# Stage ends by columns, products moved behind the transposes, and a variance from ScalarE squares in a two-layer decoder trunk

## The edit

- At the end of each FFN the last units are taken unit by unit over both column halves of tile 0, then by column half of tile 1. The last product of ACC[1][1] is held back: it runs behind the first transposes of the next stage (`last_down`), in the pool mixer behind the first means. The pool's last map and w_o's last product are held back in the same way.
- In the products that read the new tile 0, two low matmuls are moved behind the second transposes (`part`, `lows`).
- w_o's products 6 and 7 for tile 0 run ahead of the last `values`; the low part of the last attention output is taken inside the next layer norm.
- ScalarE's splits wait for a slot's use in a finer count (-2 for 0), and some splits move one unit earlier.
- Norms 1 to 4 take the variance of tile 1, and norm 5 that of tile 0, from squares: the residual sum also gives the row sums, VectorE makes the mean, and ScalarE squares and sums (`squares`). The last norm interleaves the two tiles.

```diff
+SQUARED = {1: 1, 2: 1, 3: 1, 4: 1, 5: 0}
...
-                if i == 3:
-                    g_split(3, 0, halves=(0,))
-            g_split(3, 0, halves=(1,))
-            g_split(3, 1, halves=(0,))
+                if i in (3, 4):
+                    g_split(3, 0, halves=(i - 3,))
+            g_split(3, 1)
...
-                        after(act, g_used, G_QKV + (-1, 0, 0, 1, 3, 4)[u])
+                        after(act, g_used, G_QKV + (-1, -2, 0, 1, 3, 4)[u])
                     elif f == 0:
                         after(act, g_used, 0 if u < 4 else G - 1 + 4 * it)
                     else:
-                        after(act, g_used, G0[f] + (-1, 0, 0, 2)[u] if u < 4 else G - 1 + 4 * it)
+                        after(act, g_used, G0[f] + ((-1, -2, 0, 2) if f == 2 else (-1, 0, 0, 2))[u] if u < 4 else G - 1 + 4 * it)
...
+                if f in (1, 2) and u == UNITS - 2:
+                    g_split(*next_first(f, 1), halves=(0,))
                 if f < 3 and u == UNITS - 1:
-                    g_split(*next_first(f, 1))
+                    g_split(*next_first(f, 1), halves=(0, 1)[f > 0:])
...
+            def squares(n):
+
+                t = SQUARED[n]
+                act.wait_ge(mean_done, square_count(n))
+                act.activation(squares_out, xn[:, t, :], ACT.Square, bias=mv[:, t, 1:2], scale=1.0 / 32,
+                               accum_out=rstd[:, t, 0:1]).then_inc(var_done, 1)
...
-                    g_split(f, RAW_UNITS)
+                    g_split(f, RAW_UNITS, halves=(0,))
+                    squares(FFN_EVENT[f])
+                    g_split(f, RAW_UNITS, halves=(1,))
...
+                if i == 6:
+                    g_split(3, 0, halves=(1,))
...
-            g_split(3, 0, halves=(1,))
-            o_lo(len(TASKS) - 1)
             g_split(3, 1, halves=(0,))
+            return lambda: o_lo(len(TASKS) - 1)
...
-                link(dve.scalar_tensor_tensor(xn[:, t, HALVES[h]], ACC[t][h], coef, xn[:, t, HALVES[h]], ALU.mult, ALU.add))
-
-            def variance(n, t):
+                total = {"accum_out": sums[:, h:h + 1]} if SQUARED.get(n) == t else {}
+                link(dve.scalar_tensor_tensor(xn[:, t, HALVES[h]], ACC[t][h], coef, xn[:, t, HALVES[h]], ALU.mult, ALU.add, **total))
+
+            def mean(n, t):

                 for h in range(2):
                     residual_sum(n, t, h)
-                    last = dve.bn_stats(stats[:, h, :], xn[:, t, HALVES[h]])
-                    if h == 0:
-                        note(last)
-                link(last)
+                dve.tensor_scalar(mv[:, t, 1:2], sums[:, 0:1], sums[:, 1:2], -1.0 / (32 * D), ALU.add, ALU.mult).then_inc(mean_done, 1)
+                link(dve.tensor_scalar(mv[:, t, 0:1], sums[:, 0:1], sums[:, 1:2], 1.0 / D, ALU.add, ALU.mult))
+
+            def squared_variance(n, t):
+
+                dve.wait_ge(var_done, square_count(n))
+                dve.tensor_scalar(rstd[:, t, 0:1], rstd[:, t, 0:1], EPS / ALPHA ** 2, None, ALU.add).then_inc(stat_done, 1)
+
+            def half_stats(n, t, h):
+
+                residual_sum(n, t, h)
+                note(dve.bn_stats(stats[:, h, :], xn[:, t, HALVES[h]]))
+
+            def variance(n, t, last_low=None):
+
+                if last_low:
+                    last_low()
+                dve.wait_ge(order, count[0])
...
-            def layer_norm(n, between=None):
+            def layer_norm(n, between=None, last_low=None):

                 for t in range(TT):
-                    variance(n, t)
-                    if t == 1 and between:
+                    if SQUARED.get(n) == t:
+                        mean(n, t)
                         between()
+                        squared_variance(n, t)
+                    else:
+                        for h in range(2):
+                            half_stats(n, t, h)
+                        variance(n, t, last_low if t == 0 else None)
+                        if t == 1 and between:
+                            between()
                     centre(n, t)
                     scale(n, t)
+
+            def last_norm(n):
+
+                mean(n, 0)
+                centre(n, 0)
+                squared_variance(n, 0)
+                half_stats(n, 1, 0)
+                scale(n, 0)
+                half_stats(n, 1, 1)
+                variance(n, 1)
+                centre(n, 1)
+                scale(n, 1)
...
+        def pool_maps(pe, t, groups):
+
+            if t == 0:
+                pe.wait_ge(d_scaled, POOL_UNITS)
+            for g in groups:
+                if g % 2 == 0:
+                    pe.wait_ge(u_sb, 2 * t + g // 2 + 1)
+                for j in range(2):
+                    ins = pe.matmul(ACC[t][g // 2][:, (g % 2) * GC:(g % 2 + 1) * GC], uT[t][:, 2 * g + j, :],
+                                    pool_raw(j)[:, g * GC:(g + 1) * GC], start=j == 0, stop=j == 1)
+                if g % 2 == 1:
+                    ins.then_inc(acc_done, 1)
+
+        def pool_pe(pe, last_down):
...
             means(0, 0, 0, True, True)
+            last_down(0)
             means(1, 0, P, True, False)
-            maps(0)
+            pool_maps(pe, 0, range(4))
             means(1, 1, S, False, True)
-            maps(1)
-
-        def attention_pe(pe, three, down, transposes):
+            pool_maps(pe, 1, range(3))
...
             transposes(e, 0)
+            last_down(2)
             qkv(0, 0, 0, part=0, d_counted=True)
             qkv(0, 1, 0, part=0)
             qkv(0, 0, 0, part=1)
-            qkv(0, 1, 0, part=1).then_inc(qkv_done, 1)
+            qkv(0, 1, 0, part=1, lows=range(2))
             transposes(e, 1)
+            qkv(0, 1, 0, part=1, lows=range(2, 4)).then_inc(qkv_done, 1)
...
+                if i == 7:
+                    for h in range(2):
+                        for k in (6, 7):
+                            wo(k, (0,), hs=(h,))
                 values(i)
                 if i == 6:
                     wo(5, (0,))
+            wo(5, (1,))
             for h in range(2):
-                for k in (6, 7):
-                    wo(k, (0,), hs=(h,))
-            for h in range(2):
-                for k in range(5, 8):
+                for k in range(6, 8 - h):
                     wo(k, (1,), hs=(h,))
...
+                if t == 0 and part == 0:
                     pe.wait_ge(g_lo_done, 2 * (X0[f] + 2))
-                for k in range(KT):
+                for k in range(KT if part != 1 else 0):
                     if k % 4 == 0:
                         pe.wait_ge(x_hi_done, 4 * e + 2 * t + k // 4 + 1)
-                    pe.matmul(out_, xT_hi[:, k, tok], w_hi[:, :, :, k, :], start=k == 0, stop=False)
+                    ins = pe.matmul(out_, xT_hi[:, k, tok], w_hi[:, :, :, k, :], start=k == 0, stop=False)
+                    if f > 1 and t == 0 and k == 0:
+                        ins.then_inc(d_used, 1)
                     pe.matmul(out_, xT_hi[:, k, tok], w_lo[:, :, :, k, :], start=False, stop=False)
-                for k in range(KT):
+                for k in range((KT - 2) * (part == 1), KT - 2 * (part == 0)):
                     if k % 4 == 0:
                         pe.wait_ge(x_lo_done, 4 * e + 2 * t + k // 4 + 1)
                     last = pe.matmul(out_, xT_lo[:, k, tok], w_hi[:, :, :, k, :], start=False, stop=k == KT - 1)
-                if t == 0:
+                if part == 1:
                     last.then_inc(tokens_done, 1)
-                else:
+                elif t == 1:
...
+            def last_down(f):
+                ffn_down(f, UNITS - 1, (1,), hs=(1,))
...
-                transposes(e, 0, used=(0, 2, 1, 1)[f])
+                transposes(e, 0, used=(0, 2, 0, 0)[f])
+                if f == 1:
+                    pool_maps(pe, 1, (3,))
+                elif f == 2:
+                    last_down(1)
+                elif f == 3:
+                    down(D_WO + 7, xT_hi[:, 7, :], xT_lo[:, 7, :], (1,), False, True, hs=(1,))
...
-                    gate_up_tokens(f, 0)
+                    gate_up_tokens(f, 0, part=0)
                     transposes(e, 1)
+                    gate_up_tokens(f, 0, part=1)
                     gate_up_tokens(f, 1)
...
-                ffn_down(f, last_u, (1,))
-                for h in range(2):
-                    for u in (last_u + 2, last_u + 3):
+                for u in (last_u + 2, last_u + 3):
+                    for h in range(2):
                         ffn_down(f, u, (0,), hs=(h,))
                 for h in range(2):
-                    for u in range(last_u + 1, UNITS):
+                    for u in range(last_u, UNITS - h):
...
-                    pool_pe(pe)
+                    pool_pe(pe, last_down)
                 if f == 2:
-                    attention_pe(pe, three, down, transposes)
+                    attention_pe(pe, three, down, transposes, last_down)
+                if f == 3:
+                    last_down(f)
```

(70 more changed lines are left out.)

## The computation

```python
def post_norm(x, sub, g, b):
    return layer_norm(DEEPNORM_ALPHA * x + sub, g, b)

def swiglu(x, w_gate, w_up, w_down):          # 1024 -> 2816 -> 1024
    h = jax.nn.silu(x @ w_gate) * (x @ w_up)
    return h @ w_down

for i in range(DEPTH):                        # 2 layers
    x = post_norm(x, 0.5 * swiglu(x, ...), ln_g[i, 0], ln_b[i, 0])
    mix = pool_mixer(x, ...) if i % 2 == 0 else swa_sink_attention(x, ...)
    x = post_norm(x, mix, ln_g[i, 1], ln_b[i, 1])
    x = post_norm(x, 0.5 * swiglu(x, ...), ln_g[i, 2], ln_b[i, 2])
```

## Where the time went without the edit

| what | value |
|---|---|
| median of 3 runs | 860.45 us |
| the profiled execution | 860.7 us, span 858.9 us |
| TensorE busy | 841.1 us, 98% |
| VectorE busy | 562.8 us, 66% |
| ScalarE busy | 419.3 us, 49% |
| GpSimd busy | 45.8 us, 5% |
| chain that ended last | TensorE 91%, VectorE 4% |
| DMA | 162.17 MB, mean 189 GB/s |

### Its profile

How to read it: one execution, slowest core, us unless ns; L and a number is a source line. 1 busy time by engine, 2 the same in 40 slices (tenths; PEclk the granted TensorE clock), 3 DMA queues, 4 the chain that set the end, 5 groups by cost and what they waited for, 6 DMA issues and landing times.

```text
span 858.9 us, 12145 instructions
## 1 busy us (share of the span) xinstructions
PE 841.1 (98%) x4484; PEld 711.5 (83%) x4484; DVE 562.8 (66%) x777; ACT 419.3 (49%) x651; POOL 45.8 (5%) x59
## 2 busy tenths in 40 slices
PE   7999999999999999999999999999999999999995
PEld 6888888888888888887888888887766888888885
DVE  2785655669846565668665565669898855655656
ACT  2554454552535455454445454554665544454540
POOL 0060000013000000002000000011001000000000
PEclk9999999999999999999999999999999999999998
DMA  9997555392755655556656556553454565465501
GB/s 277 348 325 243 177 195 178 116 294 101 250 192 180 203 188 195 172 179 228 205 158 229 168 177 206 185 196 123 167 167 154 172 224 196 154 229 168 182 1 49
DMA packets 116142, 162.17 MB, mean 189 GB/s; under 512 B 3936, under 2 KB 97632, under 8 KB 116112
## 3 DMA queue, kind: packets, MB, share of 16 engines
q1 hardware_dynamic: 112656, 152.06, 53.1%
q0 software_dynamic: 2496, 9.44, 3.3%
q10 hardware_dynamic: 960, 0.27, 0.1%
HBM read 160.70 MB, written 1.05 MB: 188 GB/s over the span
## 4 chain that ended last, share of the span: by engine, by line
PE 91%; DVE 4%; SPq 1%; DMA 1%; ACT 1%; issue 1%; POOL 0%; DVEq 0%; ACTq 0%
PE ps L1295 29%; PE ps L1293 17%; PE ps L1226 10%; PE ps L1227 10%; PE ps L1228 10%; PE ps L1292 4%; PE ps L1261 1%; DMA raw_g<-in_ffn_w_up 1%; PE ps L1262 1%; PE ps L1266 1%; PE ps L1092 1%; PE ps L1095 1%; PE ps L1101 1%; SPq L322 1%; PE ps L1328 1%; PE ps L1057 1%
## 5 line engine op out<-in xcount | busy, mean ns | idle before, releaser
L1295 PE MATMUL ps<-xT,g_hi 128*128 128x512 f32 x1064 | 379.3, 396 | 0.0
L1293 PE MATMUL ps<-xT,g_lo 128*128 128x256 f32 x1216 | 314.2, 279 | 0.0
L1293 PEld LDWEIGHTS ps<-xT,g_lo 128*128 128x128 f32 x1216 | 229.2, 188 | 12.5
L860 DVE TENSOR_TENSOR g_lo<-raw_g,g_hi 128x1024 fp32r<-128x1024 f32 x179 | 220.4, 1235 | 24.9 <-ACT g_hi L551 24.9
L1295 PEld LDWEIGHTS ps<-xT,g_hi 128*128 128x128 f32 x1064 | 199.7, 188 | 41.2
L870 DVE TENSOR_TENSOR gu<-ps,gu 128x512 f32<-128x512 f32 x76 | 52.5, 691 | 221.9 <-ACT gu L574 221.9
L551 ACT ACTIVATE g_hi<-raw_g 128x1024 fp32r<-128x1024 f32 x184 | 192.1, 1052 | 5.2 <-DMA raw_g<-in_ffn_w_up 3.6
L574 ACT ACTIVATE gu<-ps 128x512 f32<-128x512 f32 x76 | 45.6, 600 | 273.5 <-PE ps L1295 273.5
L1226 PE MATMUL ps<-d_hi,hT_hi 128*128 128x512 f32 x352 | 137.5, 391 | 0.0
L1227 PE MATMUL ps<-d_lo,hT_hi 128*128 128x512 f32 x352 | 137.0, 389 | 0.0
L1228 PE MATMUL ps<-d_hi,hT_lo 128*128 128x512 f32 x352 | 137.0, 389 | 0.0
(11 more groups left out here) (155 smaller groups left out, 662.0 us busy)
## 6 DMA issues: line engine op xcount, KB each, us to landing
raw_d<-in_ffn_w_down SPq DMA_DIRECT2D x87, 512.0 KB, 4.0
raw_g<-in_ffn_w_gate SPq DMA_DIRECT2D x43, 1024.0 KB, 5.5
raw_g<-in_ffn_w_up SPq DMA_DIRECT2D x43, 1024.0 KB, 7.9
raw_g<-in_attn_w_qkv SPq DMA_DIRECT2D x6, 1024.0 KB, 6.3
raw_d<-in_attn_w_o SPq DMA_DIRECT2D x8, 512.0 KB, 3.8
gb<-in_ln_g POOLq DMA_DIRECT2D x5, 512.0 KB, 3.9
gb<-in_ln_b POOLq DMA_DIRECT2D x4, 512.0 KB, 5.8
xn<-in_x SPq DMA_DIRECT2D x2, 512.0 KB, 6.1
```

What stands on the lines that cost most here:

```text
L860: dve.tensor_tensor(g_half(g_lo, g_slot(f, u), half), src(G, half), g_half(g_hi, g_slot(f, u), half).bitcast(f32), ALU.subtract).then_inc( ...
L1293: last = pe.matmul(bank[:, S:2 * S], w_lo, xT_hi[:, k, :], start=False, stop=False)
L1295: last = pe.matmul(bank, w_hi, xT[:, k, :, :], start=False, stop=k == KT - 1)
```

## Expected

TensorE, busy 98% of the span, was taken to set the time. Entries 2.4 us, attention's end with the FFN entry 1.5 and the very end 1.4 sum to 5.3 us, giving 855.2 us, range 853.3 to 857.7.

## Measured

The edit hardly moved the run time (-0.24%).

The changed kernel takes 858.11 us (median of 8 runs, 857.52 to 860.04) against 860.33 us for the kernel before (8 runs). The ratio is 0.9976, 95% interval 0.9967 to 0.9985: faster by 2.2 us, clear of the noise, but less than half of the 5.3 us forecast and outside the range that ended at 857.7 us.

The account below looks back on a forecast made before the run.

Parts of the forecast that it names:

- The two low matmuls fill the wait behind the second transposes: Entries into second and third FFN and QKV: 0.45 us of matmuls fill 0.24 us; each entry gains 0.8 us in all.
- Three matmuls fill the 0.55 us hole behind the first transposes: Entry into the third FFN: three matmuls, 0.68 us, placed where about 0.55 us is waiting; part of the entry's 0.8 us.
- Attention's end and the fourth FFN's entry gain 1.5 us: w_o products fill TensorE's 0.58 us wait for masked probabilities, normalisation starts some 2 us earlier; 1.5 us with the FFN entry.
- The end gains 1.4 us: Very end, VectorE behind: two statistics of 0.69 us to ScalarE and an early first column half save 1.4 us.
- The squares take 1.4 us off VectorE ahead of the second transposes: Ahead of the second transposes: 1.4 us of statistics leave VectorE, otherwise these transposes would now be late.
- The way to slower, a late second normalisation: Four entries: ScalarE's load delays the second normalisation 1.4 us each, 5.6 us, ending at 863.2 us; chance of slower 0.04.

## Looking back

### Why the prediction was wrong: a queue's next instruction waited for the matmuls that were moved

The kernel got faster by 2.2 us (860.33 to 858.11), where 5.3 us were forecast. **The main cause of the small gain is ScalarE's order in the three FFN entries.** At an entry TensorE transposes tile 1, ScalarE copies the transposes out of PSUM as high parts, and the products of tile 1 need that copy. ScalarE's instruction ahead of the copy is the Silu of tile 0's first units. It waits for tile 0's last low matmuls (low part of the activations by high part of the weights), and the change put two of these behind the transposes. In the kernel before all of them came first, and with the same order on ScalarE the copy began 0.64 us after the start of the transposes, at the third FFN's entry. In the changed kernel ScalarE, idle for 3.14 us until the Silu, began it at 404.05 us instead of about 402.83 (an estimate: 0.63 us after the start of the transposes, as measured where nothing is in its way), and TensorE stood idle for 0.96 us, and for 2.9 us over the three entries. With that one Silu put behind the copies and nothing else altered in the changed kernel, it took 854.14 us against 859.84 for the kernel before on the same chip (ratio 0.9933, against 0.9976 for the change as made), 3.7 us less than the change as made. With the two low matmuls put back ahead of the transposes instead, it took 855.42 us (ratio 0.9950), 2.2 us less than the change as made.

The Trainium skill, Perfetto Trace Analysis, section "DVE / Act Engine Instruction", states that the profiler's window opens when an instruction begins to execute, so the wait on its semaphores lies outside. The trace agrees: the Silu is drawn 0.38 us long at 403.77 us, and only the 3.14 us idle in front of it, released by TensorE, shows that ScalarE was held up by it.

Point by point:

- **The two low matmuls fill the wait behind the second transposes, and each of the entries into the second and third FFN and QKV gains 0.8 us: the step that failed, for the FFNs.** Entering the third FFN, from the start of these transposes to the next product it was 1.28 us before and 2.50 us after, with 0.45 us of moved work in it: 0.77 us lost. (The prediction had 1.12 us for the stretch before, read from the chain, which leaves out the first 0.16 us of the transposes.) It counted the copy from the transposes alone and did not ask what released the instruction in front of it. The entries into the second and third FFN became 0.59 and 0.47 us longer; QKV, which has no Silu there, gained 0.82 us, as forecast. With the Silu moved, the two FFN entries gain 0.61 and 0.73 us over the kernel before, and the stretch is 1.38 us with the 0.45 us in it: 0.35 us won, where the prediction had 0.24.
- **Three matmuls fill the 0.55 us hole behind the first transposes: too large.** Entering the third FFN, first transposes to first product took 1.43 us before and 1.80 us after, with 0.68 us of moved work: 0.31 us won. The eight transposes still took 1.02 us from the first to the matmul behind them, where the second ones of the same entry took 0.82: VectorE finished the second normalised half only at 395.94 us, 0.56 us after they had begun.
- **Attention's end and the fourth FFN's entry gain 1.5 us: right in mechanism, half of it eaten.** The 0.58 us wait for the masked probabilities is gone and the first product of the fourth FFN came 1.38 us earlier after the mark in QKV; behind it the hole at the Silu took 0.66 us back, leaving 0.72. With the Silu behind the copies the stretch gains 83.16 - 81.30 = 1.86 us.
- **The end gains 1.4 us: right, slightly small.** It was 1.72 us: 0.96 from the interleaved norm with squares and 0.76 from the products' column order. With the last norm put back as it was, the stretch to the end took 182.15 us, between 182.91 before and 181.19 in the changed kernel. That isolates the 0.96 us; the 0.76 us is the rest, and that it is the column order is argued.
- **The squares take 1.4 us off VectorE ahead of the second transposes, which would be late without them: right in direction, too large.** This was no term of the sum, but the condition for the entries' gain. With the Silu out of the way, going back to bn_stats in these four norms cost 2.2 us, 0.56 us each (0.44 to 0.54 by the traces). VectorE waits 0.90 us for the held-back last bank anyway, and the first statistics fit in there.
- **The way to slower, a late second normalisation, did not come.** Entering the third FFN, the Square on ScalarE and the read of its sum ended at 399.68 us, while VectorE was still at tile 0's low parts until 399.85, and moving the Silu alone closed the holes. ScalarE did make the hole, but by its order and not by its load.

With the hole repaired the change is worth 5.7 us, so the prediction's sum of 5.3 us is near what a schedule gives that the change did not have, and partly by luck: attention's end with the fourth FFN's entry gave 1.86 us for 1.5, the end 1.73 for 1.4, and the entry into the second FFN 0.61 for 0.8.

### What to carry to other kernels

When work is moved behind a point to fill a wait, list everything that its completion releases, on every engine, and look at what stands behind the released instruction in that engine's order. An engine that is busy half the time, as ScalarE is here (50%), can still hold up the kernel if its next instruction waits for something late while a ready and urgent one stands behind it. Moving the waiting instruction, not the filler, is then the repair: here one line, worth 3.7 us where the whole change had been worth 2.2.

Statistics taken off an engine that then waits for another one are worth only what is left after that wait: here 0.56 us of 1.4.

### What the runs showed that was not expected

The row sums that come with the residual sum were nearly free: VectorE's accumulator read is a record of its own, 0.08 us, behind a sum that stays 0.68 us long, against 0.69 us for the statistics it replaces.

```profile
395.85 0.68 DVE L964 SCALAR_TENSOR_TENSOR xn<-ps,xn 128x512 f32<-128x512 f32 x1
396.46 0.08 DVE L964 DVE_READ_ACCUMULATOR xn<-ps,xn 128x1 f32 x1
```

Behind the first mark, distances between fixed matmuls agreed within 0.04 us between separate executions where the code was the same, while the median time of the kernel before was 860.33 us with the changed kernel's runs and 859.84 us with the experiments'. Ahead of that mark the start alone differed by up to 0.73 us between executions of the same code. Where TensorE runs nearly without holes, such distances show differences much smaller than the times can.
